# First stage of a streaming encoder kernel: first two tiles piece by piece, tables loaded later

## The chip, the cores and the metric

The kernel runs as one program on the eight cores of one Trainium2 chip. Each core takes its own branch of the program and they do not exchange data. The metric is the device time in microseconds of the slowest core, from one launch. The median of several runs is compared.

## The reference

It is one inference step of a two-layer trunk (width 1024) on 1024 prompt tokens and on 64 tokens of a running stream that has 2048 past tokens in its caches. What matters for the change is the very first part of a layer: an RMS norm of the hidden rows and one input projection, of which the first stage computes the attention's k and v, the indexer's key and its head weights.

```python
def hybrid_layer(h, p, pos, past_k, past_v, past_k_idx, ret_state, w_in, w_out, norm_g, q_norm_g, k_norm_g, ...):
    u = rms_norm(h, norm_g) @ w_in
    (a_q, a_k, a_v, a_gate, i_q, i_k, i_w, r_q, r_k, r_v, r_gate) = split_cols(u)
    q = rms_norm(a_q.reshape(B, T, N_HEADS, HEAD_DIM), q_norm_g)
    k = rms_norm(a_k.reshape(B, T, N_KV_HEADS, HEAD_DIM), k_norm_g)
    v = a_v.reshape(B, T, N_KV_HEADS, HEAD_DIM)
    ...
    attn = dsa_attention(q, q_idx, i_w, k_all, v_all, k_idx_all, pos)     # top-256 keys by indexer score
    ret, r_new = retention(...)
    mixed = jnp.concatenate([attn * jax.nn.silu(a_gate), ret * jax.nn.silu(r_gate)], axis=-1)
    h = h + mixed @ w_out
    gate = jax.nn.sigmoid(rms_norm(h, ple_norm_g) @ ple_gate)
    h = h + gate * (p @ ple_proj)
    return h, k, v, k_idx, r_new
```

## The kernel before

**Roles.** The 1024 prompt tokens are eight tiles of 128. A core computes the layers' shared parts for all tiles that its last rows can see, so that no core waits for another: cores 0 and 3 take tiles 0 to 7 in the first layer, core 1 tiles 0 to 6, core 4 six tiles, core 5 five, core 6 three, core 2 the 64 stream tokens alone, core 7 nothing. `tiles` is that list and `n_all` its length.

**Stages.** A layer is a row of stages, each an `nc.Block()` with one instruction list for SyncE (loads and stores), ScalarE, GpSimd, VectorE and TensorE. Within a block the engines run freely and meet through semaphores; at its end they all meet. Each engine takes its instructions in the order written.

**Split numbers.** Every large product is done as three float16 matmuls. A float32 value is split into a high float16 half (ScalarE, a scaled copy) and a low one (VectorE or GpSimd: scaled value minus high half). For weights these are `high(act, n)` and `low(dve, n)` or `low_pool(pool, n)` of piece n (128 rows of the weight); for the normalised hidden tile `hidden_high` and `hidden_low`, each for half a tile (four of its eight 128x128 blocks). `projection` multiplies one tile with one weight chunk: eight k pieces of three matmuls, 128x328 for the first chunk (w_kvi, 328 columns) and 128x512 for others.

**The first stage of layer 0**, which the change edits. SyncE loads tiles 0 and 1 of x (`hidden_in`, three buffers), the eight pieces of w_kvi (`load_piece`), tile 2, the tables (`load_tables`), and then per tile the next input tile, some pieces of the next weight chunk (`share(i)`) and the stores of the keys two tiles back. ScalarE starts the two loads of `load_constants` (gains and identity), squares the first two tiles (`square`, line 623), makes all eight high halves of w_kvi (line 410), and then tile by tile the hidden high halves (477), the square of tile i + 2 and the eviction of the projection before (652). GpSimd computes the reciprocal root of each square sum (681, 683). VectorE scales the gains (719, 720), normalises tiles 0 and 1 (`normed`, 729), makes all eight low halves of w_kvi (417), then per tile the hidden low halves (483) and the key norm of the tile before (754 to 787). TensorE transposes tiles 0 and 1 (`hidden`, 803), runs the projection of tile 0 (438) when all eight low halves are there, and so on, one tile of transposes ahead of its projection, with the transposes of the keys (`keys`, 818 and 819) two tiles behind. The transposes write three PSUM banks in turn, so the second half of tile 1 takes the bank of the first half of tile 0, which `hidden_low` frees.

**Semaphores.** `s_const` counts the constants (VectorE waits ahead of the gains' scaling, TensorE ahead of the first transpose), `s_tables` the tables (VectorE waits once, ahead of tile 0's key norm), `wlo` the low halves of the weight, `hn` the normalised tiles, `hhi` the hidden high halves.

```python
                        for i in range(1 if layer else min(2, n_all)):
                            square(i)
                        if layer == 0:
                            act.wait_ge(S("gains"), 2)
```

## Time and profile before

| | us |
|---|---|
| median of 3 runs (range) | 990.65 (984.27 to 993.68) |
| the profiled execution | 987.79 |
| its span, first to last instruction, core 3 | 986.4 |
| TensorE busy, core 3 | 893.0 (91%) |
| VectorE, ScalarE, GpSimd busy | 662.9, 487.9, 327.6 |

The profile is of one execution, on its slowest core, and its times run from that core's first instruction. An engine's busy share is an average over all stages; what a change in one stage is worth is read in the timeline of that stage. In the rows, PE is TensorE's matmul, PEld its weight load, DVE is VectorE, ACT ScalarE, POOL GpSimd, SP SyncE; SPq and ACTq are the issues of DMAs by those two. L438 is line 438 of the kernel, which can be a helper's line.

### The profile page before, as it was taken

How to read it: one execution, taken by the hardware profiler on the slowest of the kernel's cores; microseconds unless marked ns; L12 is line 12 of the kernel's file. 1: busy time of each engine (PE TensorE's matmuls, PEld its weight loads, DVE VectorE, ACT ScalarE, POOL GpSimd, SP SyncE). 2: the span in 40 equal slices, each digit the busy share in tenths (PEclk: the TensorE clock that was granted, in tenths of full speed). 3: DMA queues.
4: the chain of work that ended last, by engine and by line, in shares of the span. 5: the costliest groups of instructions: out<-in, count | busy, mean ns of one | idle time of the engine just before them, and what ended most of it. 6: DMA issues, size and time to landing. Idle time of an engine off the chain costs nothing. (4 is left out here: it accounts for less than half of the span.)

```text
span 986.4 us, 15839 instructions; the slowest of 8 cores (41.7 to 986.4 us)
## 1 busy us (share of the span) xinstructions
PE 893.0 (91%) x5750; PEld 501.3 (51%) x5750; DVE 662.9 (67%) x1400; ACT 487.9 (49%) x936; POOL 327.6 (33%) x496
## 2 busy tenths in 40 slices
PE   2888988899899999998889999999999998999996
PEld 1653434444355555455556665654455554544463
DVE  3766997777798787887779888763366564334431
ACT  4635774896133343333756666652243433566311
POOL 1643432642344444343532221110243422323310
PEclk9989989899999999999999999999999999999998
DMA  6413312341100000101623332231554424442021
GB/s 215 132 54 97 96 65 86 100 168 65 48 11 22 12 22 12 64 1 38 240 73 96 108 124 92 93 101 54 154 199 149 139 99 164 160 163 85 2 71 52
DMA packets 47873, 91.83 MB, mean 93 GB/s; under 512 B 8608, under 2 KB 21152, under 8 KB 45600
## 3 DMA queue, kind: packets, MB, share of 16 engines
q1 hardware_dynamic: 47216, 90.48, 27.6%
q8 instruction: 50, 0.82, 0.4%
q14 instruction: 47, 0.39, 0.1%
q10 hardware_dynamic: 560, 0.15, 0.1%
HBM read 74.02 MB, written 16.52 MB: 92 GB/s over the span
## 5 line engine op out<-in xcount | busy, mean ns | idle before, releaser
L438 PE MATMUL PS<-W,H 128*128 128x512 f16 (+1 forms) x2256 | 496.2, 376 | 13.4 <-POOL W L426 3.3
L438 PEld LDWEIGHTS PS<-W,H 128*128 128x128 f16 x2256 | 218.6, 99 | 248.7 <-issue 12.4
L1275 DVE TENSOR_SCALAR_CACHE_REDUCE KIT<-SC,cand,rank 128x384 bf16<-128x384 f32 (+1 forms) x124 | 107.8, 870 | 3.1
L1942 PE MATMUL PS<-W,H 128*128 128x512 f16 x384 | 88.7, 384 | 3.1 <-PEq L893 1.7
L424 POOL TENSOR_SCALAR U<-U,cols 128x512 f32<-128x512 f32 (+1 forms) x48 | 39.5, 823 | 143.3 <-ACT W L410 142.9
L410 ACT ACTIVATE W<-U,cols 128x512 f16<-128x512 f32 (+1 forms) x104 | 70.6, 703 | 4.1 <-DMA U<-w_chunks 4.1
L1198 ACT ACTIVATE KIT<-SC,st 128x896 bf16<-128x896 f32 (+3 forms) x62 | 67.6, 1090 | 5.4 <-POOL st L1209 3.5
L3534 DVE SCALAR_TENSOR_TENSOR U<-PS,U 128x512 f16<-128x512 f32 (+2 forms) x88 | 50.2, 575 | 26.7 <-ACT U L3413 26.6
L3413 ACT ACTIVATE U<-PS 128x512 f16<-128x512 f32 (+2 forms) x88 | 43.8, 506 | 48.1 <-PE PS L3583 48.0
L426 POOL TENSOR_TENSOR W<-U,W 128x512 f16<-128x512 f32 x48 | 65.1, 1357 | 4.0
L1942 PEld LDWEIGHTS PS<-W,H 128*128 128x128 f16 x384 | 37.2, 99 | 47.8 <-issue 5.4
L2290 DVE SCALAR_TENSOR_TENSOR SC<-U,wi,SC 128x384 f32<-128x384 f32 (+5 forms) x42 | 50.6, 1205 | 3.8 <-ACT U L2246 0.8
L3376 ACT ACTIVATE KIT<-KIT,st 128x1024 f32<-128x1024 f32 (+6 forms) x56 | 46.2, 825 | 10.9 <-DVE st L3465 10.6
L417 DVE SCALAR_TENSOR_TENSOR W<-U,cols,W 128x512 f16<-128x512 f32 (+1 forms) x60 | 48.1, 825 | 2.9 <-ACT W L410 2.8
L483 DVE SCALAR_TENSOR_TENSOR H<-PS,H 128x512 f16<-128x512 f32 x64 | 42.2, 683 | 10.4 <-ACT H L477 10.2
L3457 DVE CUSTOM_DVE_ANT_0 KIT<-PS,SC 128x1024 f32<-128x1024 f32 (+6 forms) x56 | 45.7, 815 | 4.4 <-PE PS L3572 4.4
L2760 POOL TENSOR_TENSOR U<-U,cosT 128x1024 f32<-128x1024 f32 x8 | 18.8, 2355 | 85.9 <-DVE U L2840 85.9
L3572 PE MATMUL PS<-KP,U 128*128 128x512 f16 (+3 forms) x176 | 41.6, 350 | 5.9 <-DVE st L3457 3.9
L3583 PE MATMUL PS<-ident,KIT 128*128 128x128 f32 x280 | 46.1, 278 | 0.2 <-ACT KIT L3376 0.2
L1609 ACT ACTIVATE KIT<-SC,st 128x1024 bf16<-128x1024 f32 (+1 forms) x31 | 35.6, 1148 | 18.7 <-DVE st L1797 15.5
L477 ACT ACTIVATE H<-PS 128x512 f16<-128x512 f32 x64 | 36.0, 592 | 15.6 <-PE PS L3628 5.8
L2346 PE MATMUL PS<-KIT,U 128*128 128x512 f16 (+3 forms) x160 | 35.0, 362 | 9.0 <-ACT U L2246 4.9
(336 smaller groups left out, 1364.0 us busy)
## 6 DMA issues: line engine op xcount, KB each, us to landing
U<-w_chunks SPq DMA_DIRECT2D x104, 256.0 KB, 3.1
W<-w_chunks SPq DMA_DIRECT2D x16, 1024.0 KB, 7.7
U<-x_prompt SPq DMA_DIRECT2D x16, 512.0 KB, 4.4
p_spill<-U SPq DMA_DIRECT2D x8, 512.0 KB, 5.4
h_spill<-U SPq DMA_DIRECT2D x8, 512.0 KB, 2.6
U<-h_spill SPq DMA_DIRECT2D x8, 512.0 KB, 4.6
KIT<-p_spill SPq DMA_DIRECT2D x8, 512.0 KB, 5.8
U<-w_kvi SPq DMA_DIRECT2D x16, 164.0 KB, 4.6
```

Of the source, the lines that this page charges most:

```text
L410: nc.scalar.activation(hi, stage, ACT.Copy, scale=gain).then_inc(S("whi"), 1)
L417: nc.vector.scalar_tensor_tensor(lo, stage, gain, hi, ALU.mult, ALU.subtract).then_inc(S("wlo"), 1)
L426: nc.gpsimd.tensor_tensor(lo, stage, hi, ALU.subtract).then_inc(S("wlo_pool"), 1)
L438: last = nc.tensor.matmul(b.ap[0:r, 0:w], H16[:, x, k, here], slot[:, y, k, 0:w], start=k == 0 and x + y == 0, stop=k == KT - 1 and x == 1)
L1198: nc.scalar.activation(SIGNS[:, 0:length(t)], source(k), ACT.Sign, bias=bound(k), accum_out=tally(k)).then_inc(S("tally"), 1)
L1275: nc.vector.tensor_scalar(MARKS[:, 0:length(t)], tile_scores(j), cand[:, j:j + 1].bitcast(f32), rank[:, j:j + 1], ALU.is_ge, ALU.add, accu ...
L1942: last = nc.tensor.matmul(b.ap, H16[:, x, k, here], slot[:, y, k, :], start=starts and k == ks[0] and x + y == 0, stop=stops and k == ks[- ...
L2290: nc.vector.scalar_tensor_tensor(score, REL[n % 3][:, 0:w], head_weight, score, ALU.mult, ALU.add).then_inc(S("scored"), 1)
L3376: nc.scalar.activation(lg, lg, ACT.Exp, bias=NM[:, g % 4:g % 4 + 1], accum_out=DEN[:, 8 * (i % 2) + h:8 * (i % 2) + h + 1]).then_inc(S("pr ...
L3457: nc.vector.tensor_tensor_reduce(out=lg[:, a:a + w], in0=b.ap[:, 0:w], in1=bias, scale=HD ** -0.5 / (Q_SCALE * K_SCALE), scalar=-3e38, op0 ...
L3534: nc.vector.scalar_tensor_tensor(lo, src, P_SCALE, hi, ALU.mult, ALU.subtract).then_inc(b.freed, 1)
L3583: last = nc.tensor.transpose(b.ap[0:k, j * P:j * P + P], logits(g)[:, kt * P:kt * P + k], ident[:])
```

## The change

It has four parts, all in the first stage of layer 0.

- The per-head key gains (`kg_all`, one load for each layer) move from `load_tables` on SyncE's queue to `load_constants` on ScalarE's; both are now counted in `s_const`.
- `load_tables` (five loads) is called two tiles later in SyncE's list, and VectorE's wait for it moves from ahead of tile 0's key norm to the end of the block.
- Where a core has more than one tile (`by_piece`), SyncE loads tile 0, four weight pieces, tile 1, four weight pieces. ScalarE squares tile 0 alone, makes five high halves of the weight, the first hidden high half, the square of tile 1, the second hidden high half, and the last three high halves of the weight. VectorE normalises tile 0, makes three low halves, the first hidden low half, two low halves, the second hidden low half, normalises tile 1, and makes the last three.
- TensorE transposes tile 0, starts its projection piece by piece, each piece behind a wait for its own low half, and transposes tile 1 between the fourth and the fifth piece.

```diff
--- before.py
+++ after.py
@@ -285,17 +285,17 @@
 
             act.dma_start(cols_all[:], I["gains"].rearrange("l p g -> p l g")).then_inc(s_const, 16)
             act.dma_start(ident[:], I["c_ident"]).then_inc(s_const, 16)
+            for l in range(DEPTH):
+                act.dma_start(kg_all[:, l], I["k_norm_g"][l].rearrange("(a d) -> a d", a=1).to_broadcast([P, HD])).then_inc(s_const, 16)
 
         def load_tables(sp):
 
             at = tiles[0]
-            for l in range(DEPTH):
-                sp.dma_start(kg_all[:, l], I["k_norm_g"][l].rearrange("(a d) -> a d", a=1).to_broadcast([P, HD])).then_inc(s_tables, 16)
             for dst, src in ((tri, I["c_tri"]), (cosT, I["c_cos"][:, at:at + n_all]), (sinT, I["c_sin"][:, at:at + n_all]),
                              (decay, I["c_decay"]), (lens_all, I["c_lens"])):
                 sp.dma_start(dst[:], src).then_inc(s_tables, 16)
 
-        N_CONST, N_TABLES = 16 * 2, 16 * (5 + DEPTH)
+        N_CONST, N_TABLES = 16 * (2 + DEPTH), 16 * 5
 
         def weight(layer, c):
 
@@ -542,6 +542,7 @@
                     return () if i >= n_all else range(edge(i - 1), edge(i)) if i or layer else range(first_pieces)
 
                 late_share = layer and n_all > 1
+                by_piece = layer == 0 and n_all > 1
 
                 rA, rT = Ring(bank[0:2], ring_sems[0:2]), Ring(bank[2:5], ring_sems[2:5])
                 LAG = 2
@@ -586,15 +587,23 @@
                                 sp.dma_start(HS[i % 3][first:first + r], h_tile(layer, tiles[i])).then_inc(S(f"h_in{i % 3}"), 16)
 
 
-                        for i in range(1 if layer and n_all > 1 else 0, min(2, n_all)):
-                            hidden_in(i)
                         first = share(0)[:8 if kvi_beside else 5]
-                        for n in first:
-                            load_piece(sp, n)
+                        if by_piece:
+                            hidden_in(0)
+                            for n in first[:4]:
+                                load_piece(sp, n)
+                            hidden_in(1)
+                            for n in first[4:]:
+                                load_piece(sp, n)
+                        else:
+                            for i in range(1 if layer and n_all > 1 else 0, min(2, n_all)):
+                                hidden_in(i)
+                            for n in first:
+                                load_piece(sp, n)
                         for i in range(n_all + LAG + 1):
                             if i + 2 < n_all:
                                 hidden_in(i + 2)
-                            if i == 0 and layer == 0:
+                            if i == min(2, n_all) and layer == 0:
                                 load_tables(sp)
                             for n in share(i):
                                 if n not in first:
@@ -624,17 +633,21 @@
 
                         if layer == 0:
                             load_constants(act)
-                        for i in range(1 if layer else min(2, n_all)):
-                            square(i)
+                        square(0)
                         if layer == 0:
                             act.wait_ge(S("gains"), 2)
                         for i in range(n_all + LAG + 1):
                             if i == 0 and not late_share:
-                                for n in share(0):
+                                for n in share(0)[:5] if by_piece else share(0):
                                     high(act, n)
                             if i < n_all:
                                 for j in range(2):
                                     hidden_high(act, use["T", i, j], tiles[i], 4 * j, H_SCALE, P)
+                                    if by_piece and (i, j) == (0, 0):
+                                        square(1)
+                                if by_piece and i == 0:
+                                    for n in share(0)[5:]:
+                                        high(act, n)
 
                                 if layer and i == 0 and n_all > 1:
                                     square(1)
@@ -734,14 +747,21 @@
                                 dve.wait_ge(*y_landed(0, j))
                         normed(0)
                         for i in range(n_all + LAG + 1):
-                            if i + 1 < n_all and (i or not layer):
+                            if i + 1 < n_all and (i or not layer) and not (by_piece and i == 0):
                                 normed(i + 1)
                             if i == 0 and not late_share:
-                                for n in share(0):
+                                for n in share(0)[:3] if by_piece else share(0):
                                     low(dve, n)
                             if i < n_all:
                                 for j in range(2):
                                     hidden_low(dve, use["T", i, j], tiles[i], 4 * j, H_SCALE, 2 * i + j, P)
+                                    if by_piece and (i, j) == (0, 0):
+                                        for n in share(0)[3:5]:
+                                            low(dve, n)
+                                if by_piece and i == 0:
+                                    normed(1)
+                                    for n in share(0)[5:]:
+                                        low(dve, n)
                                 if layer and i == 0 and n_all > 1:
                                     normed(1)
                             u = i - 1
@@ -768,8 +788,6 @@
                                     last = nc.vector.scalar_tensor_tensor(dst, src, gain, hi, ALU.mult, ALU.subtract)
                                 last.then_inc(b.freed, 1)
                             if 1 <= i <= n_all:
-                                if u == 0:
-                                    dve.wait_ge(s_tables, N_TABLES)
                                 dve.wait_ge(S("krs"), 2 * u + 2)
 
                                 if u >= 3:
@@ -789,6 +807,8 @@
                             if i or late_share:
                                 for n in share(i):
                                     low(dve, n)
+                        if layer == 0:
+                            dve.wait_ge(s_tables, N_TABLES)
 
                     @block.tensor
                     def _(pe):
@@ -822,9 +842,20 @@
                             pe.wait_ge(s_const, N_CONST)
                         hidden(0)
                         for i in range(n_all):
+                            b = use["kvi", i]
+                            if by_piece and i == 0:
+                                for k in range(KT):
+                                    if k == KT // 2:
+                                        hidden(1)
+                                    if k % (KT // 2) == 0:
+                                        w = use["T", 0, k // (KT // 2)]
+                                        pe.wait_ge(w.freed, w.n + 1)
+                                    pe.wait_ge(S("wlo"), k + 1)
+                                    last = projection(layer, b, tiles[0], 0, P, range(k, k + 1))
+                                last.then_inc(b.filled, 1)
+                                continue
                             if i + 1 < n_all and (i or not layer):
                                 hidden(i + 1)
-                            b = use["kvi", i]
                             for j in range(2):
                                 pe.wait_ge(use["T", i, j].freed, use["T", i, j].n + 1)
                             if i == 0 and layer == 0:
```

## Rows read from the trace of the kernel before

**Rows 1.** The cores: span, mean granted clock of TensorE.

```profile
core 0: 978.8 us, clock 0.986
...
core 3: 986.4 us, clock 0.980
```

**Rows 2.** The page's busy time by engine: us, share of the span, instructions.

```profile
PE 893.0 (91%) x5750; PEld 501.3 (51%) x5750; DVE 662.9 (67%) x1400; ACT 487.9 (49%) x936; POOL 327.6 (33%) x496
```

**Rows 3.** Timeline, core 3, 9 to 27 us: start, duration, engine, line, what, count, idle before.

```profile
9.19 0.48 ACTq L287 DMA_DIRECT2D ident<-c_ident  x1
...
12.16 1.06 ACT L623 ACTIVATE U<-U 128x1024 f32<-128x1024 f32 x1 [1.18 <-DMA U<-x_prompt]
...
13.54 1.06 ACT L623 ACTIVATE U<-U 128x1024 f32<-128x1024 f32 x1 [0.23 <-DMA U<-x_prompt]
...
13.97 0.19 DVE L719 TENSOR_SCALAR cols<-cols 128x40 f32<-128x40 f32 x1 [13.97 <-DMA ident<-c_ident]
...
14.45 0.75 DVE L729 TENSOR_SCALAR U<-U,st 128x1024 f32<-128x1024 f32 x1 [0.22 <-POOL st L683]
...
14.60 3.77 ACT L410 ACTIVATE W<-U,cols 128x328 f16<-128x328 f32 x8
...
15.35 2.79 PE L803 MATMUL PS<-ident,U 128*128 128x128 f32 x12 [15.35 <-DVE U L729]
...
16.60 3.85 DVE L417 SCALAR_TENSOR_TENSOR W<-U,cols,W 128x328 f16<-128x328 f32 x8
...
18.27 1.06 ACT L477 ACTIVATE H<-PS 128x512 f16<-128x512 f32 x2
...
20.36 1.28 DVE L483 SCALAR_TENSOR_TENSOR H<-PS,H 128x512 f16<-128x512 f32 x2
...
21.10 1.11 PE L803 MATMUL PS<-ident,U 128*128 128x128 f32 x4 [2.96 <-DVE H L483]
...
22.01 4.67 PE L438 MATMUL PS<-W,H 128*128 128x328 f16 x24
```

**Rows 4.** Timeline, core 3, 26 to 38 us.

```profile
26.71 0.45 ACT L652 ACTIVATE U<-PS 128x328 f32<-128x328 f32 x1 [2.32 <-PE PS L438]
...
27.39 3.50 PE L438 MATMUL PS<-W,H 128*128 128x328 f16 x24
...
29.63 0.29 DVE L780 TENSOR_TENSOR U<-U,st 128x128 f32<-128x128 f32 x1 [1.62 <-POOL st L706]
...
30.94 1.66 DVE L729 TENSOR_SCALAR U<-U,st 128x1024 f32<-128x1024 f32 x1
...
32.52 1.28 DVE L483 SCALAR_TENSOR_TENSOR H<-PS,H 128x512 f16<-128x512 f32 x2
...
33.89 3.50 PE L438 MATMUL PS<-W,H 128*128 128x328 f16 x24
```

**Rows 5.** Stretches, core 3: length, busy PE, PEld, DVE, ACT, POOL, granted clock, DMA.

```profile
42.00:48.00 6.00, 5.76 (x44) 4.27 (x42) 5.54 (x15) 4.53 (x11) 4.22 (x9) 1.00 0.75 180
...
68.00:70.00 2.00, 2.00 (x6) 0.76 (x5) 0.68 (x2) 0.10 (x1) 0.00 (x0) 0.50 0.02 3
```

**Rows 6.** TensorE by form, core 3, 22 to 24.4 and 24.4 to 26.7: busy, mean ns.

```profile
L438 PE MATMUL PS<-W,H 128*128 128x328 f16 x9 | 2.6, 468 | 0.0
...
L438 PE MATMUL PS<-W,H 128*128 128x328 f16 x16 | 2.5, 308 | 0.0
```

**Rows 7.** Timeline, core 0, first projection.

```profile
16.02 5.64 PE L438 MATMUL PS<-W,H 128*128 128x328 f16 x24
```

**Rows 8.** DMA issues, core 3, 0 to 60 us: count, KB each, median us to landing.

```profile
U<-x_prompt SPq DMA_DIRECT2D x8, 512.0 KB, 5.4
...
U<-w_kvi SPq DMA_DIRECT2D x8, 164.0 KB, 5.1
...
ident<-c_ident ACTq DMA_DIRECT2D x1, 64.0 KB, 4.8
kg<-k_norm_g SPq DMA_DIRECT2D x2, 32.0 KB, 4.7
```

## The prediction

> **What bounds the kernel now.** I read the cores first [rows 1]: core 3 sets the time with a span of 986.4 us, core 0, which runs the same program, is 7.6 us shorter. The profiled run took 987.79 us, so 1.4 us lie around the span; the median of the three runs is 2.9 us above it. The page's busy shares [rows 2] name TensorE, busy for 91% of the span. The change only touches the first stage, so its timeline on core 3 decides [rows 3]. What the reader is to see there: TensorE transposes tile 0 and half of tile 1 from 15.35 on, then stands still for 2.96 us until 21.10, because the bank it needs next is still to be read by VectorE; VectorE has eight low halves of the weight (0.48 us each, 16.60 to 20.45) in its queue ahead of the low halves of the hidden tile (20.36, two of them, 0.64 each). Only at 22.01 do the 24 matmuls of the first projection start; they end at 26.68. So in this stretch VectorE's order is what ends last.
>
> Two more things belong to the picture. First, behind the first projection hangs a chain [rows 4]: ScalarE evicts it at 26.71, VectorE normalises the keys at 29.63, only then tile 3 at 30.94 and the low halves of tile 2 at 32.52, and the third projection starts at 33.89, though the second had ended at 30.89. From there on TensorE is nearly full (5.76 of 6 us in the stretch 42 to 48 [rows 5]). So the third projection's start, and with it the stage's end and all that follows, moves with the end of the **first projection**, 26.68. That is the number to recompute. Second, the matmuls of that projection come at two speeds [rows 6]: nine up to 24.4 with records of 468 ns, sixteen behind it with 308 (one record falls in both stretches). The granted-clock column reads 1.00 for both, but the durations are those of the 1.2 and the 2.4 GHz level. At the higher one 24 of them take 3.50 us, 0.146 each [rows 4]; what is left of 4.67 gives 0.275 for each of the nine at the lower level.
>
> **The constants come later.** The two loads of the key gains move from SyncE to ScalarE's queue, behind the identity, and are counted in the semaphore for which VectorE waits before it scales the gains and TensorE before its first transpose. Queued behind VectorE's wait are the scaling, and by it every high half on ScalarE. Each issue takes ScalarE 0.48 us (the identity's [rows 3]), so the second load's issue starts at 9.19 + 2 x 0.48 = 10.15. The table load and the first square shift: the table load would end near 11.9, and the first square starts at 12.16 when its tile lands, so this costs nothing. A load of the key gains took 4.7 us to land, the identity 4.8 [rows 8]. That gives 14.85 to 14.95; I take 15.0 for the scaling in place of 13.97. The bounds: 14.0, if they land with the identity, and 16.0, if the two small loads line up behind it with a further 1 us each in that crowded queue. The first high half then starts not at 14.60 but at 15.24 (0.27 behind the scaling's start). It was the second square (13.54 to 14.60) that held it before; now that square sits later, and ScalarE idles from 13.2 to 15.24.
>
> **The order of the first two tiles.** ScalarE, with 0.47 us for each high half (3.77 for eight), 1.06 for a square and 0.53 for a hidden high half [rows 3]: five high halves 15.24 to 17.59; hidden 0, first half, to 18.12; square of tile 1 to 19.18; hidden 0, second half, to 19.71; three more high halves to 21.12. VectorE: tile 0 normalised 15.24 to 15.99 (0.75), three low halves to 17.43, first hidden low half as soon as its high half is there, 18.2 to 18.85, two low halves to 19.8, second hidden low half 19.8 to 20.44. Normalising tile 1 needs the root of its square; from a square's start to the normalising it took 2.29 us (12.16 to 14.45), so 18.12 + 2.29 = 20.41, just then free: 20.44 to 21.19. The last three low halves end at 22.63.
>
> TensorE transposes tile 0 from 16.05 to 17.9 (eight at 0.233, twelve took 2.79 [rows 3]) and then waits for the first hidden low half, until 18.85. From here it always has work: pieces 0 to 3 are ready at 19.33 at the latest, before it comes to the fourth; tile 1 is normalised at 21.19, before the fourth piece is done. Twelve matmuls at 0.275 end at 22.15, eight transposes of tile 1 at 24.0, and of the last twelve I let two run slow and ten fast, by the point, 24.4, at which core 3 changed before: 0.55 + 1.46, which ends the first projection at 26.0. The ten added waits of TensorE find their semaphore already up, and I cost them at nothing because each is met before its turn; what covers them is VectorE's lead, 22.63 against 24.0 for the last pieces. If that cover is gone, the loss is at most the lead of a weight load over its matmul, about 0.1 us each, 1 us in all. **The sum: 26.0 - 26.68 = -0.7 us.** It is small although TensorE starts 3.15 us sooner, since four more transposes (0.93 us) stand between its start and the projection's end and more of it runs at the slow level. The second projection follows at 27.1 to 30.6, its hidden halves being ready at about 25.3.
>
> How far this moves is bounded by the clock. If all 24 matmuls run slow: 18.85 + 24 x 0.275 + 1.86 = 27.3, 0.6 later than now. If all run fast, with transposes at half their time: 18.85 + 3.5 + 0.93 = 23.3, 3.4 sooner. Core 0 tells which way it leans: there the 24 took 5.64 us [rows 7], by the same arithmetic some 17 at the lower level, so the clock also rose late there; I keep to the value of core 3's own row.
>
> **Loads and tables.** The same x and w_kvi loads go out in the same number; the second tile now goes behind four weight pieces, so those are issued about 0.5 us earlier and it lands some 2 us later, at about 16; its square is due at 18.12. A w_kvi piece takes 5.1 us to land [rows 8]; the last is out by 13.2, there by 18.3, used at 20.6. The five tables leave the queue in front of tiles 3 and 4 and come behind tile 4, whose load waits for tile 1's normalising (21.2): 5 x 0.48 = 2.4 us of SyncE, ahead of one staged piece of the next weight and the outputs of tile 0, which aren't due before VectorE's keys at about 29. A tile takes 5.4 us to land [rows 8], so tile 4 is there by about 27, and ScalarE comes to its square at about 28. No gain and no loss. VectorE's wait for tables moves to the stage's end, where they have long landed; the one it leaves, ahead of the keys, was satisfied already, the releaser of 29.63 being GpSimd: nothing.
>
> **A rule that speaks against the change.** In this case's rows the level rose while the first projection's matmuls ran, with an idle 2.96 us and four transposes just ahead of them [rows 3, 6]. The new order puts eight transposes into the middle of them. The Trainium skill, "TensorE: Matmul & The Clock Gate", Part 4 (PE-mode transpose), says that transposes don't count as a busy array in the same way and don't bring the fast clock on. If so, the interlude could hold the rise back, and the whole projection would run slow. By the page the sum would be the slow bound above; by the row it is the value I took. No row here shows the new order.
>
> **The rivals.**
> A, the small shift above: own time 987.1, against the median 989.9.
> B, a larger gain: the clock rises while the interlude runs, the first projection ends between 23.3 and 25, and the slow normalising at 30.94 (1.66 us against 0.75 at 14.45 [rows 3, 4]) meets no other engine's work: 2 to 4 us, 987.6. For it: TensorE works without a gap from 18.85; against it: core 0, with 17 at the lower level.
> C, the other side: **the constants and the slow clock**. The transposes in the middle hold the rise back (+0.6), and each us by which the key gains land after 15.0 is one more, as all three engines' queues start behind that wait. With 16.0, +1.6 us, 992.3. It decides against the change from a first projection that ends after 26.68, that is from scaling at 15.7 with the clock as now, or from no rise at all before 26. For it: the DMA queues are full in this stretch, and the rule above; against it: 4.7 us for that very load.
> D, nothing arrives: the start gains, but the cadence behind it takes it, or the clock's dip at the stage's end does. There the stretch 68 to 70 was granted 0.50 [rows 5] while 512-wide matmuls ran; how much of them falls into such a dip varies by a us or so with when the stage gets there. 990.6.
> E, that the new order isn't in force on the deciding core: it has eight tiles and the first layer, so the flag is set. Two in a hundred, also 990.6.
>
> **How the numbers follow.** A 0.43, B 0.20, C 0.20, D 0.15, E 0.02. The predicted time is A's, 989.9. The mechanisms span -3.4 to +2 (C with one us of the waits' cost), 987.2 to 992.7; the three runs of the same kernel lie from 984.3 to 993.7, and a median of a few can sit 3 us off: 984.5 to 994. A measurement of this kernel can tell about 1%, 10 us, from no change, and no case comes near: within 1% 0.94, faster 0.04, slower 0.02.
>
> **What would show each step.** On core 3, against the start of the scaling: scaling 1.0 us later (about 15.0 at the same start of the loads); the first kvi matmul 3.1 us sooner, near 18.9; the eight transposes of tile 1 in one block between the fourth and fifth piece; VectorE's last kvi low half ahead of the fifth piece's matmuls; the first eviction near 26.0; the third projection about 0.7 us sooner, and the stage's last matmul by as much. The prediction is wrong if the scaling comes after 16, if TensorE idles between pieces, if the table loads make ScalarE wait for tile 4, or if the time moves by more than 4 us, since then something outside the first stage has changed.

## The result, and the profile after

Over 32 runs of each kernel the changed one takes 985.2 us in the median and the kernel before 988.14: ratio 0.9973, 95% interval 0.9959 to 0.9986, so 2.7 us less (1.4 to 4.1). The median of the three runs that the forecast started from, 990.65, had sat 2.5 us above the 32. The profiled execution of the changed kernel took 984.66 us. Ratios and mean spans, here and below, leave out the executions in which the cores of a die ran at a lower granted clock and took longer.

The cores of the changed kernel, span and mean granted clock, against [rows 1]:

```profile
core 0: 976.8 us, clock 0.988
...
core 3: 983.3 us, clock 0.984
```

Core 3 still sets the time. Its timeline at the start of the first stage, in the columns of [rows 3]; ahead of the landing that releases VectorE at 17.18 nothing on that engine can run:

```profile
9.49 0.48 ACTq L287 DMA_DIRECT2D ident<-c_ident  x1
...
9.99 0.93 ACTq L289 DMA_DIRECT2D kg<-k_norm_g  x2
...
13.38 1.06 ACT L632 ACTIVATE U<-U 128x1024 f32<-128x1024 f32 x1 [1.15 <-DMA U<-x_prompt]
...
17.18 0.19 DVE L732 TENSOR_SCALAR cols<-cols 128x40 f32<-128x40 f32 x1 [17.18 <-DMA kg<-k_norm_g]
...
17.48 2.56 ACT L410 ACTIVATE W<-U,cols 128x328 f16<-128x328 f32 x5 [2.94 <-DVE cols L733]
...
18.38 1.94 PE L823 MATMUL PS<-ident,U 128*128 128x128 f32 x8 [18.38 <-DVE U L742]
...
21.30 3.46 PE L438 MATMUL PS<-W,H 128*128 128x328 f16 x12 [0.99 <-DVE H L483]
...
24.56 1.92 PE L823 MATMUL PS<-ident,U 128*128 128x128 f32 x8
...
26.26 2.37 PE L438 MATMUL PS<-W,H 128*128 128x328 f16 x12
...
32.19 1.17 DVE L742 TENSOR_SCALAR U<-U,st 128x1024 f32<-128x1024 f32 x1
...
34.65 3.50 PE L438 MATMUL PS<-W,H 128*128 128x328 f16 x24
```

The times are from the profile's start. Counted instead from the start of the scaling of the gains (13.97 before, 17.18 after), the first projection starts at +8.04 before and +4.12 after, and ends at +12.71 and at 26.26 + 2.37, +11.45. The scaling itself sits 1.81 us behind the first square before and 3.80 after. The DMA issues of the first 40 us (count, size, median us to landing; against [rows 8]) show what VectorE now waits for: the key gains take 5.8 us to land, the identity 3.8, and the weight pieces beside them 6.2 in place of 5.1.

```profile
U<-x_prompt SPq DMA_DIRECT2D x7, 512.0 KB, 5.0
U<-w_kvi SPq DMA_DIRECT2D x8, 164.0 KB, 6.2
...
ident<-c_ident ACTq DMA_DIRECT2D x1, 64.0 KB, 3.8
kg<-k_norm_g ACTq DMA_DIRECT2D x2, 32.0 KB, 5.8
```

The first instruction of the next stage on VectorE, a cast, tells when the first stage ended on core 3. Before, and then after:

```profile
75.33 0.23 DVE L2266 CAST U<-ident 128x128 f16<-128x128 f32 x1 [6.52 <-PEq L572]
```

```profile
75.28 0.23 DVE L2297 CAST U<-ident 128x128 f16<-128x128 f32 x1 [5.80 <-PEq L573]
```

So of the 3.1 us between the two profiles next to nothing has arrived at the stage's end. That the two ends agree is a sum of unlike parts: in the changed kernel the third projection starts 0.76 us later than before (34.65 against 33.89), the eighth ends 1.02 later, and the stage's last 24 matmuls give the time back. Before, and then after:

```profile
67.21 7.79 PE L438 MATMUL PS<-W,H 128*128 128x512 f16 x24
```

```profile
67.92 7.03 PE L438 MATMUL PS<-W,H 128*128 128x512 f16 x24
```

In a second profile of the kernel before (e1_before) these 24 took 6.47 us. So their length changes by over a us without any edit.
When the time is compared stretch by stretch, between the same two VectorE instructions in both kernels, most of the 3.1 us lies in a stretch that the change doesn't edit, 161 to 222 us: 60.7 us before, 57.6 after. That stage begins with ScalarE waiting for weight pieces. Timeline of core 3, 163 to 178 us, before:

```profile
164.26 0.72 ACT L410 ACTIVATE W<-U,cols 128x512 f16<-128x512 f32 x1 [1.83 <-DMA U<-w_chunks]
...
168.00 1.37 ACT L410 ACTIVATE W<-U,cols 128x512 f16<-128x512 f32 x2 [1.85 <-DMA U<-w_chunks]
...
175.19 1.03 PE L2572 MATMUL PS<-U 128*128 128x128 f16 x8 [3.03 <-DVE U L2514]
```

And after:

```profile
164.40 0.72 ACT L410 ACTIVATE W<-U,cols 128x512 f16<-128x512 f32 x1 [2.06 <-DMA U<-w_chunks]
...
166.87 0.72 ACT L410 ACTIVATE W<-U,cols 128x512 f16<-128x512 f32 x1 [0.16 <-DMA U<-w_chunks]
...
173.39 0.62 PE L2603 MATMUL PS<-U 128*128 128x128 f16 x8 [1.32 <-DVE U L2545]
```

The stage starts at the same time, but before the change one piece lands late (ScalarE idle 1.85 us at 168.00 where it now idles 0.16), VectorE falls behind, TensorE stands 3.03 us in place of 1.32, and behind that idle time its granted clock is lower. The stretch 175 to 180 in the columns of [rows 5], before and after (granted clock 0.50 and 1.00):

```profile
175.00:180.00 5.00, 3.63 (x15) 1.72 (x16) 3.47 (x8) 3.00 (x6) 3.66 (x5) 0.50 0.17 48
```

```profile
175.00:180.00 5.00, 4.39 (x21) 2.04 (x22) 3.88 (x8) 4.32 (x8) 3.48 (x6) 1.00 0.48 153
```

### The profile page after: what moved, and what is told of

It reads as the page before. It is cut to its first block and busy times, and to the rows that moved or that the text cites. A ratio compares the mean times of both kernels' runs of the same rounds, so it can differ in the third digit from the quotient of the medians.

```text
span 983.3 us, 15840 instructions; the slowest of 8 cores (41.9 to 983.3 us)
## 1 busy us (share of the span) xinstructions
PE 890.1 (91%) x5750; PEld 499.4 (51%) x5750; DVE 661.7 (67%) x1400; ACT 487.5 (50%) x936; POOL 327.8 (33%) x496
## 5 line engine op out<-in xcount | busy, mean ns | idle before, releaser
L3565 DVE SCALAR_TENSOR_TENSOR U<-PS,U 128x512 f16<-128x512 f32 (+2 forms) x88 | 50.2, 575 | 26.7 <-ACT U L3444 26.6
```

The costliest lines, as they stand in the source:

```text
L3565: nc.vector.scalar_tensor_tensor(lo, src, P_SCALE, hi, ALU.mult, ALU.subtract).then_inc(b.freed, 1)
```

## The experiments

Ratios are to the kernel before on the same chip in the same runs, with 95% intervals. "Mean span" is the mean over a kernel's runs of one core's span; for core 3 it is 986.1 us for the kernel before (89 runs) and 983.6 for the changed one (49), for core 0 975.6 and 976.2. So the whole gain is core 3's, 2.5 us (1.9 to 3.0); core 0, with the same edit, has none.

**The two kernels again** (e1_before, e2_after, and later e12_after_again): no edit.

> The kernel before, unchanged, for a second profile of it. Every theory expects a ratio of 1.000 within 0.003. Theory S (the gain is made in the first stage and carried): on cores 0 and 3 the first projection ends and the first stage's last matmul falls at the same distance from the first square as before (14.5 us for the end of the first projection on core 3, 15.5 on core 0, within 1). Theory K (most of the gain is a clock dip that happened to be shorter in the one profile of the changed kernel): between 160 and 225 us this second profile of the kernel before differs by 1 to 3 us from the first one, although nothing was changed.

> The changed kernel, unchanged, for a second profile of it beside the others. Theory S: ratio 0.997, first stage's end against the first square about 1.3 us sooner than in the kernel before on core 3. Theory K: the stretch 160 to 225 us differs by 1 to 3 us from the first profile of this kernel, in either direction.

> The changed kernel once more, for a third profile beside the others: the first stage's end on core 3 between 75.0 and 75.8 us (75.28 and 75.59 in two profiles; the kernel before 75.33 and 75.94), the ratio 0.997 to 0.9985.

Measured: 1.0002 (0.9987 to 1.0016); 0.9985 (0.9969 to 1.0001); 0.9981 (0.9965 to 0.9997). One kernel's profiles differ from each other: the kernel before spans 986.4 and 983.2 us on core 3, and one late stretch takes 71.1 and 67.8 us in them. A single pair of profiles can't carry a difference of 3 us; mean spans and the table below carry more.

**The order of the pieces alone** (e3_pieces), key gains and tables as before:

```diff
-            for l in range(DEPTH):
-                act.dma_start(kg_all[:, l], ...).then_inc(s_const, 16)
         def load_tables(sp):
+            for l in range(DEPTH):
+                sp.dma_start(kg_all[:, l], ...).then_inc(s_tables, 16)
-                            if i == min(2, n_all) and layer == 0:
+                            if i == 0 and layer == 0:
                                 load_tables(sp)
```

(the wait for the tables is back ahead of tile 0's key norm, too.)

> Only the piece by piece order of the first two tiles; key gains and tables are loaded and waited for as before. Theory S: the scaling of the gains falls back to 1.8 us behind the first square (3.8 with the key gains in front), the first projection starts and ends 2 us sooner than in the changed kernel, and the total gain over the kernel before is about 3 us, ratio 0.995 to 0.997. Rival T (the later tables make the gain, by freeing the DMA queues for the third and fourth tile): no gain here, ratio 0.999 to 1.001, and ScalarE waits for the third tile.

**The loads alone** (e4_tables), the reverse: the kernel before with the key gains among the constants and the tables two tiles later.

```diff
+            for l in range(DEPTH):
+                act.dma_start(kg_all[:, l], ...).then_inc(s_const, 16)
-            for l in range(DEPTH):
-                sp.dma_start(kg_all[:, l], ...).then_inc(s_tables, 16)
-                            if i == 0 and layer == 0:
+                            if i == min(2, n_all) and layer == 0:
                                 load_tables(sp)
```

> Only the loads: key gains among the constants on ScalarE's queue, tables two tiles later, the wait for them at the block's end; the order of pieces as before. Theory S: the constants land 2 us later than in the kernel before, the high halves start some 1.7 us later, and the kernel is 1 to 2 us slower, ratio 1.001 to 1.002. Rival T: the tables' place is what pays, ratio 0.997 to 0.998.

Measured: 0.9982 (0.9964 to 0.9999) for the order, 0.9991 (0.9979 to 1.0003) for the loads. Neither value lies in a range that theory S or theory T had given for it. In mean spans the order alone has 984.1 on core 3 and 974.1 on core 0, the loads alone 985.6 and 978.0: without the new order the loads cost core 0 2.4 us and core 3 nothing that can be told. The profiles say more. Start of the order-alone kernel on core 3:

```profile
13.19 1.06 ACT L632 ACTIVATE U<-U 128x1024 f32<-128x1024 f32 x1 [2.02 <-DMA U<-x_prompt]
13.37 0.19 DVE L732 TENSOR_SCALAR cols<-cols 128x40 f32<-128x40 f32 x1 [13.37 <-DMA ident<-c_ident]
...
18.88 3.46 PE L438 MATMUL PS<-W,H 128*128 128x328 f16 x12 [0.56 <-DVE H L483]
...
23.35 1.83 PE L438 MATMUL PS<-W,H 128*128 128x328 f16 x12
...
29.82 1.66 DVE L742 TENSOR_SCALAR U<-U,st 128x1024 f32<-128x1024 f32 x1
...
31.53 1.25 PE L823 MATMUL PS<-ident,U 128*128 128x128 f32 x8 [2.13 <-DVE U L742]
...
32.77 4.48 PE L438 MATMUL PS<-W,H 128*128 128x328 f16 x19
```

and of the loads-alone kernel:

```profile
12.87 1.06 ACT L623 ACTIVATE U<-U 128x1024 f32<-128x1024 f32 x1 [0.84 <-DMA U<-x_prompt]
...
17.17 0.19 DVE L719 TENSOR_SCALAR cols<-cols 128x40 f32<-128x40 f32 x1 [17.17 <-DMA kg<-k_norm_g]
...
24.21 4.40 PE L438 MATMUL PS<-W,H 128*128 128x328 f16 x24
```

Behind the first square the scaling comes after 0.18 us in the one and 4.30 in the other, so with the key gains in the wait the constants are late whatever the order. The pieces too: at the same order they take 6.7 us to land with the key gains beside them and 5.1 without (core 0: 6.9 and 4.8). The order alone ends the first projection at 25.18, 3.4 sooner than the changed kernel, but the chain behind it takes part back: the normalising lasts 1.66 us again, TensorE stands 2.13 us, and 19 matmuls of the third projection take 4.48 us, part of them at the lower level. Its stage ends at 74.18 on core 3. The loads-alone kernel starts its first projection 2.2 us later than the kernel before, and still its stage ends 0.4 us earlier on core 3 (74.90); on core 0 it ends 0.6 later (68.72).

What the tables' later place is worth alone isn't shown. The loads-alone kernel has the key gains' delay in it, and the order-alone kernel differs from the versions of the next section (981.7 on core 3, 972.7 on core 0) by the tables' place and by what the first key norm waits for, both at once.

**The key gains off the critical wait** (e5_kg_free, e6_kg_sp, e11_kg_sp_again). In the first they stay on ScalarE's queue but have a semaphore of their own:

```diff
-                act.dma_start(kg_all[:, l], ...).then_inc(s_const, 16)
+                act.dma_start(kg_all[:, l], ...).then_inc(s_kg, 16)
-        N_CONST, N_TABLES = 16 * (2 + DEPTH), 16 * 5
+        N_CONST, N_TABLES, N_KG = 16 * 2, 16 * 5, 16 * DEPTH
                             if 1 <= i <= n_all:
+                                if u == 0 and layer == 0:
+                                    dve.wait_ge(s_kg, N_KG)
```

> The changed kernel, with the two key gain loads at the same place of ScalarE's queue but counted in a semaphore of their own, for which VectorE waits only ahead of the first tile's key norm. Theory W (it is the wait that cost, not the loads): the gains are scaled within 2 us of the first square instead of 3.8 to 4.8, the first projection ends 2 us sooner than in the changed kernel on cores 0 and 3, and the ratio is 0.995. Rival Q (the loads themselves crowd the queue, and the identity lands as late as the key gains did): scaling still 3 us or more behind the first square, ratio 0.997 to 0.998 as for the changed kernel.

In the second (and its repeat) SyncE issues them behind the third tile:

```diff
                             if i + 2 < n_all:
                                 hidden_in(i + 2)
+                            if i == 0 and layer == 0:
+                                for l in range(DEPTH):
+                                    sp.dma_start(kg_all[:, l], ...).then_inc(s_kg, 16)
```

> As the last one, but the two key gain loads are issued by SyncE behind the third input tile, the tables two tiles later as in the change. Both theories on the constants expect the scaling within 1 us of the first square, as with the pieces alone (0.2 to 0.8); the first stage ends 2 to 3 us sooner than in the kernel before, ratio 0.994 to 0.997, the best of all versions or equal to the pieces alone.

> The version with the key gains behind the third tile on SyncE's queue once more, for more runs and a second profile: ratio 0.994 to 0.996 again, the first stage ending 2 to 3 us sooner than in the kernel before on both cores.

Measured: 0.9959 (0.9942 to 0.9977); 0.9944 (0.9927 to 0.9960) and 0.9965 (0.9950 to 0.9980), medians 981.8 and 983.9 us. The mean spans of core 0 tell the two apart: 975.8 with the loads on ScalarE's queue, 972.7 with them on SyncE's behind the third tile. The reason stands in the timeline of core 0 in the kernel with the semaphore of its own:

```profile
6.90 0.19 DVE L732 TENSOR_SCALAR cols<-cols 128x40 f32<-128x40 f32 x1 [6.90 <-DMA ident<-c_ident]
...
9.90 0.57 ACT L410 ACTIVATE W<-U,cols 128x328 f16<-128x328 f32 x1 [2.07 <-DMA U<-w_kvi]
10.88 1.19 ACT L410 ACTIVATE W<-U,cols 128x328 f16<-128x328 f32 x2 [0.41 <-DMA U<-w_kvi]
13.21 0.57 ACT L410 ACTIVATE W<-U,cols 128x328 f16<-128x328 f32 x1 [1.14 <-DMA U<-w_kvi]
...
15.04 3.46 PE L438 MATMUL PS<-W,H 128*128 128x328 f16 x12 [3.69 <-DVE H L483]
```

The scaling is free at 6.90, but now ScalarE waits for the weight pieces, 3.6 us in three waits, and the first projection starts at 15.04, no sooner than in the changed kernel (14.79 there on this core). With the loads behind the third tile it starts at 12.01. On core 3 it starts at 21.30 in the changed kernel, at 20.94 without the wait, and at 18.79 and 19.83 with the loads moved too. So taking the key gains out of the wait alone brings 0.4 us at most: neither theory W, which asked for 2 us on both cores, nor Q, which asked for a late scaling, was right. The loads as traffic ahead of the pieces hold the start back as well, and only both together bring it forward by 1.5 to 2.8 us. One expectation was missed here too: on core 3 the scaling of e6_kg_sp still came 3.22 us behind the first square (0.74 in the repeat), released by the identity, which took 5.5 us to land.

On core 3 the stage of that last kernel ends at 72.25 and 71.83 in two profiles (before 75.33 and 75.94), on core 0 at 65.7 and 65.9 (before 68.1 and 68.2). **This version beats both kernels**: its two measurements average 4.5 us less than the kernel before, and its mean span on core 3 is 1.9 us below the changed kernel's (1.1 to 2.8).

**A pause at the stage's end** (e7 to e10). The question was whether a shift of the first stage is carried one for one, and whether the gain in the later stretch is chance of timing. VectorE fills one or two buffers with zeros behind the last eviction, which was meant to delay everything that follows without touching the stage itself:

```diff
+                        if layer == 0 and n_all > 1:
+                            dve.wait_ge(first_use(1, 0).filled, 1)
+                            for pause in (HN[0], HN[1]):
+                                nc.vector.memset(pause, 0.0)
```

(e9 and e10 have `(HN[0],)` alone.)

> The kernel before with a pause at the end of the first stage: two memsets of VectorE of 128x1024, behind the last projection of the stage and ahead of its end, 1 to 2 us in all. Theory R (what the first stage gains or loses is carried through to the end, one for one): the span of core 3 and of core 0 grows by the length of the pause, read in the profile. Theory K (later stages answer to a shift by other clock dips, so that a shift of 1 to 2 us comes out as anything between -2 and +4 us on one core): the spans of core 0 and core 3 move by different amounts, and one of them by less than half the pause or more than twice.

> The changed kernel with the same pause. Theory R: core 3 and core 0 are slower than the changed kernel by the length of the pause (1 to 2 us), and slower than the kernel before with the pause by -2.7 us, as without it. Theory K: the difference to the kernel before with the pause is another than -2.7 us on core 3 and +1 us on core 0.

> The kernel before with half the pause at the end of the first stage, one memset (0.91 us, 1.1 with its start). Theory R (a shift of the stage's end is carried one for one): 1.1 us over the kernel before on cores 0 and 3. Theory K (where the later clock dips fall answers to the shift): core 3 differs from that by more than 1 us, either way.

> The changed kernel with the same half pause. The first stage itself ends 0 to 1 us sooner than in the kernel before. Theory R': the 2.7 us belong to the change wherever the stages fall: again -2.7 us against the kernel before with the same half pause. Theory K: they belong to how the stages lie against the clock's dips; the difference on core 3 is -0.5 plus or minus what the dips give, and need not be -2.7 (with the whole pause it was +0.2).

Measured: 1.0032 (1.0012 to 1.0051), 1.0030 (1.0014 to 1.0046), 1.0013 (0.9993 to 1.0033), 1.0007 (0.9987 to 1.0027). In mean spans of core 3: 989.5 and 989.1 with two fills, 987.5 and 986.9 with one, in the old and the new order. So the new order is ahead by 0.5 and by 0.6 us in place of 2.5. Each of these two differences alone is uncertain by about 2 us; their mean is 1.9 below the 2.5, with a range of 0.4 to 3.4, so that part of the gain goes with the pause is likely and its size is not known. The single profiles do not agree on it: the new order is 2.2 us ahead in the pair with two fills and 0.6 behind in the pair with one.

The pause was not the plain delay that it was meant to be. The fills are as long as meant (0.91 us, 1.07 apart), here in the old order on core 3:

```profile
72.71 0.91 DVE L795 MEMSET U<- 128x1024 f32 x1 [5.29 <-PE PS L438]
73.79 0.91 DVE L795 MEMSET U<- 128x1024 f32 x1 [0.16 <-issue]
75.00 0.23 DVE L2270 CAST U<-ident 128x128 f16<-128x128 f32 x1 [0.31 <-PEq L572]
```

yet that stage ends at 75.00, pause included, no later than without it, since from the second to the third projection it took 5.20 us in place of 6.50 before any fill ran. Both kernels with a pause in the old order show this 5.20, the two profiles of the kernel before 6.50 and 6.49. What the pause cost came behind it: TensorE stands idle through the fills, and the first projection of the next stage then runs slowly. Core 3 of the kernel before, and then with two fills:

```profile
76.76 0.62 PE L2326 MATMUL PS<-U 128*128 128x128 f16 x8 [1.75 <-DVE U L2272]
77.21 5.34 PE L438 MATMUL PS<-W,H 128*128 128x512 f16 x24
```

```profile
76.43 1.04 PE L2330 MATMUL PS<-U 128*128 128x128 f16 x8 [4.00 <-DVE U L2276]
77.26 7.70 PE L438 MATMUL PS<-W,H 128*128 128x512 f16 x24
```

From 77 to 82 us the granted clock is 1.00 in the first and 0.50 in the second. These 24 matmuls took 5.34 us in all ten profiles without a pause, on both cores, and 6.48 to 7.85 in the four with one. The following 30 us of core 3 (75 to 105) grew by 2.1 to 3.4 us with it.

The later stretch keeps its difference under the pause. Core 3, us, one profile each:

```
                       order  stage end  161 to 222  block load
before                 old    75.33      60.7        behind
e1_before              old    75.94      59.6        behind
e4_tables              old    74.90      61.6        behind
e7_before_pause        old    75.00      60.7        behind
e9_before_pause1       old    73.90      60.0        behind
after                  new    75.28      57.6        ahead
e2_after               new    75.59      59.6        ahead
e12_after_again        new    75.35      57.5        ahead
e3_pieces              new    74.18      57.6        ahead
e5_kg_free             new    74.35      57.8        ahead
e6_kg_sp               new    72.25      57.8        ahead
e11_kg_sp_again        new    71.83      58.1        ahead
e8_after_pause         new    76.60      58.0        ahead
e10_after_pause1       new    75.72      57.8        ahead
```

The stretch is named by its bounds in the kernel before; it runs between the same two VectorE instructions in all. It stays 2.2 to 2.7 us shorter in the new order with a pause, while the first stage then ends 1.6 to 1.8 later than in the old order with one. So the gain in the later stretch is not carried over from the first stage. It goes with the kernel, pause or not, with one exception: e2_after, the changed kernel, has the 59.6 of e1_before.

**How the stretch gets longer** shows in all fourteen profiles and on both cores. What differs is the longest time that TensorE stands idle between 9 and 17 us behind the stretch's start. It is at most 1.94 us in the ten cases in which the stretch takes 57.5 to 58.6 us (eight on core 3, two on core 0), and 2.10 to 3.54 in the other seventeen, in which it takes 59.6 to 61.6 (left out: core 0 of e2_after, mean clock 0.962, 68.0 us). In e2_after on core 3 the pieces land late too: ScalarE waits 2.37 and 1.00 us for them, and TensorE stands idle for 2.20 us, its granted clock then at 0.66 over 5 us. In the eight cases read for it, four on each core, ScalarE's waits for the pieces add up to 2.4 to 4.5 us, and TensorE's longest idle time, 1.4 to 3.5 us, is about 1 us shorter each time. So late pieces, a longer idle time of TensorE and a lower clock behind it go together, in the old order and in the new.

**Why the pieces land late** stays open. A candidate is the last column: where in time the load of a block of instructions falls on the DMA engines. Before the change, DMA queues of core 3 from 161 to 170 us (packets, MB, share of 16 engines); the second row is it:

```profile
q1 hardware_dynamic: 864, 1.57, 57.5%
q8 instruction: 1, 0.02, 0.9%
q14 instruction: 1, 0.01, 0.6%
```

After it, from 150 to 158 us, where the queues move no data:

```profile
q8 instruction: 1, 0.02, 0.7%
```

On core 3, in all five profiles of the old order the block's load falls 0.4 to 4.3 us behind the start of that stage, among the loads of the weight pieces for which ScalarE waits; in all nine of the new one 7 to 8 us ahead of it. But the load's place does not decide. In e2_after it falls 7.5 us ahead, and the pieces were late all the same. On core 0 it falls 3.4 to 5.4 us behind the start in every kernel; there the stretch mostly takes 60 to 61 us, yet 58.0 and 58.6 in the two kernels of the new order with a pause. No run moved the block's load alone.

## Why the prediction was right or wrong

**The outcome.** Forecast -0.7 us, measured -2.9 in the medians, -1.4 to -4.1 by the ratio. "No change that can be told" holds, and the time, 985.2, lies inside the range's lower end; 2.5 of the 4.7 us by which the forecast of 989.9 misses come from the median of three that it started from, the rest from the change. That the time falls inside the range is owed to the range's width, since most of the gain came from a place that the forecast did not have. The interval excludes the -0.7 itself.

**The constants: the step that failed.** Forecast 15.0, that is 1.0 us later against the first square, with bounds 14.0 to 16.0. Measured 2.0 later on core 3 in the profile above (1.81 to 3.80; 2.5 and 2.1 in the two repeats) and 2.9 on core 0 (1.7 to 4.6). So it lay at or past the upper bound, and by the text's own test, "if the scaling comes after 16", the step is wrong. The row it was taken from showed the key gains landing in 4.7 us when SyncE issued them behind the pieces; in ScalarE's queue, together with the first pieces, they took 5.8, and the pieces 6.2 in place of 5.1. A second cost was not in the sum at all: the traffic itself. The kernel with a semaphore of its own shows it on core 0, where the first projection starts no sooner although the scaling does.

**From the scaling to the first projection: right within half a us.** Forecast start +3.85 us behind the scaling, measured +4.12; without a gap between the pieces from there on, as forecast, so the ten added waits show no cost. Forecast end +11.0, measured +11.45. The first twelve matmuls took 3.46 us (forecast 3.3), the eight transposes 1.92 (1.86), the last twelve 2.37 (2.0): four or five at the lower level, where two were taken.

**The chain behind the first projection: its length was wrong.** In the changed kernel too the third projection starts through the chain behind the first, but its distance was not fixed: on core 3, from the first's end to the third's start, 7.21 us before, 6.02 after, 7.59 in the order-alone kernel (on core 0 5.92 and 6.02, so nothing was won there). That it "moves with the end of the first projection" held only to a us or so. By the profile's clock the third projection was to start 0.7 us sooner; it started 0.76 later.

**The rule on transposes.** On core 0 the last twelve took 1.83 us right behind the eight transposes:

```profile
14.79 3.46 PE L438 MATMUL PS<-W,H 128*128 128x328 f16 x12 [0.88 <-DVE H L483]
...
18.05 1.14 PE L823 MATMUL PS<-ident,U 128*128 128x128 f32 x8
19.02 1.83 PE L438 MATMUL PS<-W,H 128*128 128x328 f16 x12
```

That is 0.15 us each, the higher level, and the transposes themselves went from 0.24 each (1.94 for eight in the row of core 3 at 18.38) to 0.14, so the rise came before or within the interlude. The slow bound, which the Trainium skill's page "TensorE: Matmul & The Clock Gate", Part 4, would have given, did not come about on either core; whether the transposes counted for the rise or only didn't undo it, no run here separates.

**Tables: no wait, as forecast.** Tile 4's square (30.92) waited for nothing. That their later place brings neither gain nor loss has no test of its own: the loads-alone kernel shows the sum of the tables' place and the constants' delay.

**The stage's sum.** The forecast -0.7 for the stage's end stands against -0.05 in the pair of profiles, -0.2 in the mean of two and three profiles on core 3 and -0.5 on core 0. The size fits by luck, from other terms. The constants cost 1 to 2 us more than the forecast, and the chain from first to third projection gave 1.2 back on core 3. Core 3's first square sat 1.2 us later (13.38 against 12.16), which no term had; it moves by as much without any edit (12.16 and 13.39 in the two profiles of the kernel before, 13.38, 13.50 and 14.16 in the three of the changed one). And the stage's last 24 matmuls took 7.79 us in the one profile and 7.03 in the other.

**Outside the stage: not foreseen.** Rival B had the right sum, 2 to 4 us, for the wrong reason: the first projection ended 11.45 us behind the scaling where B asked for 8.3 to 10. The late constants of C were there, and more than its +1, yet the kernel isn't slower. What C and A lacked is about 2 us in the stretch 161 to 222 of core 3 (60.1 in the mean of two profiles before, 58.2 in three after). The prediction set 4 us as the sign that something outside the stage had changed; 2.7 already were mostly that. The place is shown, by fourteen profiles, and so is what happens in it: late pieces, a longer idle time of TensorE, a lower clock. Why the pieces land late is not.

## What to carry to other kernels

A semaphore that gates a stage's start should count only what that start needs: the two loads of key gains, first used at 31.43, held the scaling back by 2 to 3 us. But the wait is only part of it: loads that nothing waits for still delay those beside them. Only moved behind the third tile did they turn a gain of 1.5 to 2.7 us (three measurements) into one of 3.5 to 5.5 (two). Where a forecast is below 1% of the kernel, compare the stretches between equal instructions over several profiles and on a second core with the same edit before the gain is put down to the edit. Other stages moved by 1 to 3 us here with edits that don't touch them, so a difference of that size needs a control with a comparable edit. And a pause put in as a control has effects of its own: here it let TensorE's clock fall at the start of the next stage.

## What the runs showed of the hardware

- Two loads of 32 KB of repeated short rows in a second queue made the 164 KB loads beside them land later, in kernels of equal order: 6.7 us against 5.1 on core 3 and 6.9 against 4.8 on core 0 (loads alone against the kernel before), 6.2 against 4.5 and 6.0 against 4.4 (changed kernel against the order alone).
- Float32 transposes of 128x128 took 0.24 us each at the start of the stage and 0.14 each on core 0 behind the first twelve matmuls, where the level rose before or within them.
- Blocks of instructions show in the DMA queues beside the data (16 KB on q8, 8 KB on q14). In the first stage on core 3 one such load on q14 fell 2.9 to 3.3 us behind the start of the second projection in three profiles (two of the kernel before, the order alone), and there the second to the third projection took 6.5 to 6.9 us; in the other eleven it fell ahead of that start, and they took 5.2 to 5.3. On core 0 the order-alone kernel took 6.27 with no such load near, so this is a coincidence in time, not a cause shown.
- TensorE idle for 2.9 to 4.1 us at a stage's start, in the kernels with a pause, had its next 24 matmuls of 128x512 take 6.5 to 7.9 us; idle for 1.75, in all others, 5.34.
- A fill of 128x1024 float32 took VectorE 0.91 us. Two of them cost 3.4 us of core 3's mean span in the old order and 5.4 in the new, one of them 1.3 and 3.2, each uncertain by 1 to 2 us.
